# Two-deep buffers for memory attention and for the conv's second diagonals, with the conv eviction moved from ScalarE to VectorE

## The chip, the cores and the metric

The kernel runs on the 8 cores of one Trainium2 chip. Each core works alone on two of the 16 sequences of 2048 tokens; nothing passes between cores. The metric is device time in microseconds of the slowest core, as the median of several runs. The profile is one further execution, taken by the hardware profiler. Engines: TensorE (PE, with its weight loads PEld), VectorE (DVE), ScalarE (ACT), GpSimd (POOL), SyncE (SP, which issues DMAs here).

## The reference

Two layers, each x + RMSNorm(W_out(concat(branch, memory attention) * silu(gate))), all inputs of a layer read from one projection of RMSNorm(x). The branch of layer 0 is a chunked retention, that of layer 1 a causal depthwise convolution of 31 taps over 1536 channels. Cut to what the change touches:

```python
def conv_branch(proj, dw_w, dw_b, ln_g, ln_b):
    u, g, xq, gate = jnp.split(proj, [...], axis=-1)
    glu = u * jax.nn.sigmoid(g)
    y = lax.conv_general_dilated(glu, dw_w[:, None, :], window_strides=(1,),
        padding=[(CONV_WIDTH - 1, 0)], feature_group_count=BRANCH_WIDTH, ...) + dw_b
    y = jax.nn.silu(layernorm(y, ln_g, ln_b))
    return y, xq, gate

def memory_attention(xq, mem_k, mem_v):          # 4 heads of 128, 256 memory tokens
    scores = einsum('bshd,bmhd->bhsm', q, mem_k) * (XATTN_HEAD_DIM ** -0.5)
    p = softmax(scores, axis=-1)
    return einsum('bhsm,bmhd->bshd', p, mem_v)
```

## The kernel before

A core goes through its two sequences in groups of T = 512 tokens, eight groups in all, and puts each group through layer 0 and then layer 1. Activations stay in SBUF: in layer 1 features lie on the partitions and the 512 tokens along the free dimension. Weights come in blocks of 1 MB through three rotating buffers (`WS`).

There is no scheduler. Each `P.op` appends one operation (which may be several instructions) to the program; `finish` gives each engine its operations in the order in which they were appended. An operation waits for the last writer of all that it reads and for writer and readers of all that it writes, by named keys such as `ps6` (a PSUM bank) or `diagA`; the waits stand ahead of its first instruction, and the engine does nothing behind them until they are met. So the order in which the Python code appends operations is the order of each engine.

Layer 1 runs: norm and transposes; the input projection with the gated product `gluT`; the queries `xqT` and the gates `yT` (`feature_major_blocks`, whose last activations run on ScalarE, L604); then the **conv stage**; then the statistics of the layer norm (ScalarE makes bf16 copies and squares, L919 and L921, TensorE sums them by a matrix of ones); the normalised and gated conv output; the memory attention; the output projection.

The conv stage takes 12 blocks (`cb`) of 128 channels. A tap is a 128x128 matmul with a diagonal matrix of that tap's weights, over a window of `gluT` shifted by the tap, and all 31 taps add up in PSUM bank 6 or 7 in turn. The diagonals are made anew for each block: VectorE makes taps 0 to 15 into `diagA` (`fda`, L883: 16 instructions), ScalarE taps 16 to 30 into `diagB` (`fdb`, L893: 15 instructions). TensorE runs the 16 matmuls of `fca` (L900), then the 15 of `fcb` (L908). ScalarE evicts the bank with the bias into `convT` (L911). There is one `diagA` and one `diagB`, so each is filled again only when its matmuls are done.

`mem_attn` runs in both layers, so 16 times in all. For each of four heads: two score matmuls into banks 0 and 1, two exponentials on ScalarE (L537) into `pT`, two matmuls with the memory values into bank 2, two with ones into bank 3 for the softmax's sums, and on VectorE a reciprocal of bank 3 (L542), the product of bank 2 with it (L543) and the product with the gate (L545). All matmuls outside the conv and the transposes go through the helper `mm_group` and stand under its line 499. `out_proj` follows: its matmuls wait for all 16 chunks of `yT`.

Of the kernel before, what the change touches and what calls it, by code (L numbers as in the profile page):

```python
# [23 lines left out]
T = NCH * 128  # L24
# [180 lines left out]
def build_program(nseq, seqlen, layers=(0, 1)):  # L205
# [32 lines left out]
    with ExitStack() as st:  # L238
        P = Prog(nc, st)
# [9 lines left out]
        def a16(off_bytes, shape):  # L249
            n = int(np.prod(shape))  # L250
            ap = arena[:, off_bytes // 2: off_bytes // 2 + n]
            return ap
# [4 lines left out]
        KB = 1024  # L257
# [11 lines left out]
        convT = a32(0, [12 * T]).rearrange("p (c t) -> p c t", c=12)  # L269
# [7 lines left out]
        zb = [a32(38 * KB + i * 2 * KB, [T]) for i in range(2)]  # L277
        ab = [a16(42 * KB + i * KB, [T]) for i in range(2)]
        diagA = a16(44 * KB, [16 * 128]).rearrange("p (j c) -> p j c", j=16)
        diagB = a16(48 * KB, [16 * 128]).rearrange("p (j c) -> p j c", j=16)  # L280
        ARENA_KEYS = []

        xqT = P.sb("xqT", [128, 4, T], BF16)
        yT = P.sb("yT", [128, 16, T], BF16)
        pT = [P.sb(f"pT{i}", [128, T], BF16) for i in range(2)]
        rinv = P.sb("rinv", [128, T], F32)
        ontT = P.sb("ontT", [128, 12, 128], BF16)
        xtmp = P.sb("xtmp", [128, T], F32)
        state = P.sb("state", [128, NH, DV], F32)
        state_bf = P.sb("state_bf", [128, NH, DV], BF16)  # L290
        gluT = P.sb("gluT", [128, 12, T + 32], BF16)
        ident = P.sb("ident", [128, 128], BF16)
        ones = P.sb("ones", [128, 128], BF16)
        identf = P.sb("identf", [128, 128], F32)
# [7 lines left out]
        dw = P.sb("dw", [128, 12, CW], F32)  # L302
        dwb = P.sb("dwb", [128, 12], F32)
# [8 lines left out]
        memv = P.sb("memv", [128, 2, 512], BF16)  # L312
# [5 lines left out]
        def bank(i):  # L318
            return psum[:, i, :]
# [82 lines left out]
        for g in range(ng):  # L402
            ang, red, r = rtmp
            P.dve(lambda e, g=g: e.tensor_tensor(
                out=ang[:], in0=posf[:, g * NCH:(g + 1) * NCH].unsqueeze(2).broadcast_to([128, NCH, 64]),
                in1=invf[:].unsqueeze(1).broadcast_to([128, NCH, 64]), op=ALU.mult),
                reads=["posf", "invf"], writes=["rt0"])
            for which, shift in ((1, 0.0), (0, math.pi / 2)):
                def f_red(e, shift=shift):
# [19 lines left out]
                P.act(lambda e, which=which: e.activation(out=rope[:, which], in_=red[:], func=AF.Sin),  # L429
                      reads=["rt1"], writes=[f"rope{which}"])  # L430
            P.act(lambda e: e.mul(out=rope[:, 2], in_=rope[:, 1], mul=-1.0), reads=["rope1"], writes=["rope2"])
            P.dma("sp", "ropest", lambda e, g=g: e.dma_start(
                out=rope_s[:, :, g * NCH:(g + 1) * NCH, :].rearrange("w p c d -> p w c d"), in_=rope[:]),
# [60 lines left out]
        def mm_group(out_ap, pairs, reads, wkey):  # L494
            def f(e):
                ins = None
                n = len(pairs)
                for i, (l, r) in enumerate(pairs):
                    ins = e.matmul(out_ap, lhsT=l, rhs=r, start=(i == 0), stop=(i == n - 1))  # L499
                return ins  # L500
            P.pe(f, reads=reads, writes=[wkey])
# [28 lines left out]
        def mem_attn():  # L530
            sc = 128.0 ** -0.5
            for hd in range(4):
                for mc in range(2):
                    bk = mc
                    mm_group(bank(bk), [(memkT[:, hd, mc * 128:(mc + 1) * 128], xqT[:, hd, :])],
                             ["memkT", "xqT"], f"ps{bk}")
                    P.act(lambda e, mc=mc, bk=bk: e.activation(out=pT[mc][:], in_=bank(bk), func=AF.Exp, scale=sc),  # L537
                          reads=[f"ps{bk}"], writes=[f"pT{mc}"])
                mm_group(bank(2), [(memv[:, mc, hd * 128:(hd + 1) * 128], pT[mc][:]) for mc in range(2)],
                         ["memv", "pT0", "pT1"], "ps2")  # L540
                mm_group(bank(3), [(ones[:], pT[mc][:]) for mc in range(2)], ["ones", "pT0", "pT1"], "ps3")
                P.dve(lambda e: e.reciprocal(out=rinv[:], in_=bank(3)), reads=["ps3"], writes=["rinv"])  # L542
                P.dve(lambda e: e.tensor_tensor(out=xtmp[:], in0=bank(2), in1=rinv[:], op=ALU.mult),  # L543
                      reads=["ps2", "rinv"], writes=["xtmp"])
                P.dve(lambda e, hd=hd: e.tensor_tensor(out=yT[:, 12 + hd, :], in0=xtmp[:], in1=yT[:, 12 + hd, :],  # L545
                                                        op=ALU.mult),
                      reads=["xtmp", f"yT{12 + hd}"], writes=[f"yT{12 + hd}"])

        def wo_prefetch(L):
            if L == 0:  # L550
# [44 lines left out]
        def feature_major_blocks(nblk, first_mc, silu):  # L595
            for b in range(nblk):
                w, wk = w_next()
                for s in range(4):
                    bk = IPB[(b * 4 + s) % len(IPB)]
                    mm_group(bank(bk), [(w[:, k, s * 128:(s + 1) * 128], hT[:, k, :]) for k in range(8)],  # L600
                             [wk] + hT_keys, f"ps{bk}")
                    mc = first_mc + 4 * b + s
                    if silu:
                        P.act(lambda e, mc=mc, bk=bk: e.activation(out=yT[:, mc, :], in_=bank(bk), func=AF.Silu),  # L604
                              reads=[f"ps{bk}"], writes=[f"yT{mc}"])
                    else:
                        P.act(lambda e, mc=mc, bk=bk: e.activation(out=xqT[:, mc, :], in_=bank(bk), func=AF.Copy),
                              reads=[f"ps{bk}"], writes=["xqT"])
                w_issue()
# [241 lines left out]
        def layer1(gi, gs, tok0):  # L851
# [4 lines left out]
            for i in range(3):  # L856
                wu, ku = w_next()
                wg, kg = w_next()
                for s in range(4):
                    cb = 4 * i + s  # L860
# [12 lines left out]
                w_issue()  # L873
            feature_major_blocks(1, 0, False)
            feature_major_blocks(4, 0, True)
            for cb in range(12):
                bk = 6 + (cb % 2)

                def fda(e, cb=cb):
                    ins = None  # L880
                    for j in range(16):
                        if True:
                            ins = e.tensor_scalar(out=diagA[:, j, :], in0=identf[:], scalar1=dw[:, cb, j:j + 1], scalar2=None,  # L883
                                                  op0=ALU.mult)
                        else:
                            ins = e.activation(out=diagA[:, j, :], in_=ident[:], func=AF.Copy, scale=dw[:, cb, j:j + 1])
                    return ins
                P.op("dve", fda, reads=["ident", "identf", "dw"], writes=["diagA"])

                def fdb(e, cb=cb):  # L890
                    ins = None
                    for j in range(15):
                        ins = e.activation(out=diagB[:, j, :], in_=ident[:], func=AF.Copy, scale=dw[:, cb, 16 + j:17 + j])  # L893
                    return ins
                P.act(fdb, reads=["ident", "dw"], writes=["diagB"])

                def fca(e, cb=cb, bk=bk):
                    ins = None
                    for j in range(16):
                        ins = e.matmul(bank(bk), lhsT=diagA[:, j, :], rhs=gluT[:, cb, j:j + T], start=(j == 0), stop=False)  # L900
                    return ins
                P.pe(fca, reads=["diagA", f"glu{cb}", "gluhist"], writes=[f"ps{bk}"])

                def fcb(e, cb=cb, bk=bk):
                    ins = None
                    for j in range(15):
                        k = 16 + j
                        ins = e.matmul(bank(bk), lhsT=diagB[:, j, :], rhs=gluT[:, cb, k:k + T], start=False, stop=(j == 14))  # L908
                    return ins
                P.pe(fcb, reads=["diagB", f"glu{cb}", "gluhist"], writes=[f"ps{bk}"])  # L910
                P.act(lambda e, cb=cb, bk=bk: e.activation(out=convT[:, cb, :], in_=bank(bk), func=AF.Identity,  # L911
                                                           bias=dwb[:, cb:cb + 1]),
                      reads=[f"ps{bk}", "dwb"], writes=[f"conv{cb}"])
            P.act(lambda e: e.activation(out=gluT[:, :, 0:30], in_=gluT[:, :, T:T + 30], func=AF.Copy),
                  reads=[f"glu{cb}" for cb in range(12)] + ["gluhist"], writes=["gluhist"])
# [110 lines left out]
```

How the kernel before makes its waits and increments, by code:

```python
                def body(eng, stream=stream, fin=fin):  # L164
                    for waits, fn, inc in stream:
                        for s, v in waits.items():
                            eng.wait_ge(sems[s], v)
                        ins = fn(eng)
                        if inc is not None:
                            if isinstance(ins, (list, tuple)):
                                for x in ins:
                                    x.then_inc(sems[inc[0]], inc[1])
                            else:
                                ins.then_inc(sems[inc[0]], inc[1])
                    if fin:
                        for s, v in fin.items():
                            eng.wait_ge(sems[s], v)
```

## Time and profile before

| | |
|---|---|
| median of 3 runs | 5146.73 us (5143.94 to 5176.5) |
| the profiled execution, device time | 5137.94 us |
| its span on the slowest core (core 5) | 5136.4 us |
| spans of the eight cores | 5008.9 to 5136.4 us |
| TensorE matmuls busy | 3164.1 us, 62% of the span |
| ScalarE busy | 1752.2 us, 34% |
| VectorE busy | 1674.9 us, 33% |

A row of the timeline is one instruction, or a run of equal ones: its start in us from the span's start, how long it (or the run) took, engine, line, operation, what it writes and reads, how many; in brackets how long the engine had idled before it and what ended that. Matmuls are pipelined, so the busy time of one row of matmuls reaches a little into the next. In a row of a group the columns are busy time in all and mean of one in ns, then the idle time ahead of it and what ended it.

### The profile page before, as it was taken

How to read it: one execution, taken by the hardware profiler on the slowest of the kernel's cores; microseconds unless marked ns; L12 is line 12 of the kernel's file. 1: busy time of each engine (PE TensorE's matmuls, PEld its weight loads, DVE VectorE, ACT ScalarE, POOL GpSimd, SP SyncE). 2: the span in 40 equal slices, each digit the busy share in tenths (PEclk: the TensorE clock that was granted, in tenths of full speed). 3: DMA queues.
4: the chain of work that ended last, by engine and by line, in shares of the span. 5: the costliest groups of instructions: out<-in, count | busy, mean ns of one | idle time of the engine just before them, and what ended most of it. 6: DMA issues, size and time to landing. Idle time of an engine off the chain costs nothing.

```text
span 5136.4 us, 44486 instructions; the slowest of 8 cores (5008.9 to 5136.4 us)
## 1 busy us (share of the span) xinstructions
PE 3164.1 (62%) x14048; PEld 1431.6 (28%) x14048; DVE 1674.9 (33%) x3779; ACT 1752.2 (34%) x4184; POOL 315.4 (6%) x350
## 2 busy tenths in 40 slices
PE   0074865658474784738737387374856568483884
PEld 0032322323132331323313232132322323132331
DVE  1134235232342324342243322434234232433224
ACT  0033352333423243333523335233342424423252
POOL 1010001000010000100001000010001000010000
PEclk9985987769786796959868598686977679695886
DMA  9993202202021111302013020120202111031101
GB/s 140 136 180 58 91 1 86 81 33 91 33 94 49 59 57 37 130 33 88 3 57 134 33 90 1 69 99 33 91 17 93 58 55 69 33 118 50 66 1 49
DMA packets 84518, 346.15 MB, mean 67 GB/s; under 512 B 6848, under 2 KB 47040, under 8 KB 56000
## 3 DMA queue, kind: packets, MB, share of 16 engines
q1 hardware_dynamic: 49744, 308.64, 17.0%
q0 software_dynamic: 34544, 34.67, 6.4%
q8 instruction: 117, 1.92, 0.2%
q14 instruction: 113, 0.93, 0.1%
HBM read 358.04 MB, written 54.53 MB: 80 GB/s over the span
## 4 chain that ended last, share of the span: by engine, by line
PE 52%; ACT 20%; DVE 14%; issue 9%; DMA 3%; POOL 2%; DVEq 0%; ACTq 0%; SPq 0%; POOLq 0%
PE psum L499 37%; PE psum L908 9%; ACT arena L893 8%; DVE rinv L542 4%; ACT junk L772 2%; ACT arena L797 2%; DMA WS<-win_s 2%; DVE state L748 2%; ACT arena L947 1%; DMA X<-x 1%; DVE arena L945 1%; ACT arena L911 1%; POOL small L784 1%; DVE arena L943 1%; PE psum L738 1%
## 5 line engine op out<-in xcount | busy, mean ns | idle before, releaser
L499 PE MATMUL psum<-hT,WS 128*128 128x512 bf16 (+1 forms) x4160 | 921.8, 385 | 44.6 <-DMA WS<-win_s 29.8
L883 DVE TENSOR_SCALAR arena<-identf,dw 128x128 bf16<-128x128 f32 x1536 | 309.7, 280 | 805.2 <-PE psum L900 804.9
L499 PEld LDWEIGHTS psum<-hT,WS 128*128 128x128 bf16 x4160 | 412.1, 99 | 551.1 <-issue 82.8
L908 PE MATMUL psum<-gluT,arena 128*128 128x512 bf16 x1440 | 437.9, 471 | 189.5 <-ACT arena L893 189.5
L499 PE MATMUL psum<-arena,yT 128*128 128x512 bf16 x2048 | 482.4, 401 | 84.9 <-DVE yT L545 84.9
L893 ACT ACTIVATE arena<-ident,dw 128x128 bf16<-128x128 bf16 x1440 | 431.9, 391 | 0.0
L499 PE MATMUL psum<-pT,memv 128*128 128x512 bf16 x128 | 64.5, 606 | 561.5 <-ACT pT L537 385.4
L499 PE MATMUL psum<-WS,hT 128*128 128x512 bf16 x1824 | 405.3, 385 | 0.0
L900 PE MATMUL psum<-gluT,arena 128*128 128x512 bf16 x1536 | 347.7, 378 | 0.0
L499 PEld LDWEIGHTS psum<-arena,yT 128*128 128x128 bf16 x2048 | 208.2, 102 | 365.8 <-issue 149.6
L908 PEld LDWEIGHTS psum<-gluT,arena 128*128 128x128 bf16 x1440 | 160.8, 116 | 465.1 <-issue 381.1
L571 ACT ACTIVATE junk<-psum 128x512 bf16<-128x512 f32 x128 | 76.6, 598 | 568.6 <-PE psum L499 568.6
L542 DVE RECIPROCAL rinv<-psum 128x512 f32<-128x512 f32 x64 | 214.9, 3358 | 130.8 <-PE psum L499 130.8
L499 PEld LDWEIGHTS psum<-WS,hT 128*128 128x128 bf16 x1824 | 181.2, 100 | 220.2 <-issue 12.9
L604 ACT ACTIVATE yT<-psum 128x512 bf16<-128x512 f32 x256 | 151.4, 598 | 254.6 <-PE psum L499 254.5
L911 ACT ACTIVATE arena<-psum,dwb 128x512 f32<-128x512 f32 x96 | 66.2, 689 | 472.1 <-PE psum L908 472.1
L664 ACT ACTIVATE arena<-psum,zs 128x192 bf16<-128x192 f32 (+2 forms) x320 | 100.4, 390 | 316.3 <-PE psum L499 316.3
L485 PE MATMUL psum<-ident,hb 128*128 128x128 bf16 x512 | 64.8, 307 | 231.2 <-ACT hb L477 220.0
L900 PEld LDWEIGHTS psum<-gluT,arena 128*128 128x128 bf16 x1536 | 148.9, 97 | 184.8 <-issue 2.5
L810 PE MATMUL psum<-ident,arena 128*128 128x128 bf16 x384 | 52.3, 308 | 236.0 <-ACT ontT L815 179.6
L499 PEld LDWEIGHTS psum<-pT,memv 128*128 128x128 bf16 x128 | 8.7, 104 | 614.3 <-issue 614.3
L692 DVE TENSOR_TENSOR arena<-psum,xi 128x1024 bf16<-128x1024 bf16 x32 | 39.2, 1225 | 430.2 <-PE psum L687 429.9
(114 smaller groups left out, 3340.3 us busy)
## 6 DMA issues: line engine op xcount, KB each, us to landing
WS<-win_s SPq DMA_DIRECT2D x184, 1024.0 KB, 4.9
arena<-wout_s SPq DMA_DIRECT2D x32, 2048.0 KB, 8.1
X<-x SPq DMA_DIRECT2D x32, 512.0 KB, 6.4
out<-X SPq DMA_DIRECT2D x32, 512.0 KB, 2.6
win_s<-ret_w_in POOLq DMA_DIRECT2D x12, 1024.0 KB, 108.1
win_s<-conv_w_in POOLq DMA_DIRECT2D x11, 1024.0 KB, 175.4
WS<-wkv_s SPq DMA_DIRECT2D x4, 1024.0 KB, 8.6
wout_s<-ret_w_out POOLq DMA_DIRECT2D x2, 2048.0 KB, 167.4
```

Of the source, the lines that this page charges most:

```text
L499: ins = e.matmul(out_ap, lhsT=l, rhs=r, start=(i == 0), stop=(i == n - 1))
L542: P.dve(lambda e: e.reciprocal(out=rinv[:], in_=bank(3)), reads=["ps3"], writes=["rinv"])
L604: P.act(lambda e, mc=mc, bk=bk: e.activation(out=yT[:, mc, :], in_=bank(bk), func=AF.Silu), reads=[f"ps{bk}"], writes=[f"yT{mc}"])
L664: ins = e.activation(out=Vb[:, c, lo:hi], in_=bank(bk)[:, lo - 512 * vb: hi - 512 * vb], func=AF.Copy, scale=zs[:, h:h + 1])
L748: ins = e.scalar_tensor_tensor(out=state[:, h, :], in0=state[:, h, :], scalar=cdec[h], in1=o, op0=ALU.mult, op1=ALU.add)
L772: ins = e.activation(out=junk[:, n * DV:(n + 1) * DV], in_=o, func=AF.Square, accum_out=sq[:, n:n + 1])
L797: ins = e.activation(out=ON[:, h * DV:(h + 1) * DV], in_=o, func=AF.Identity, scale=rs[:, n:n + 1], bias=nm[:, n:n + 1])
L883: ins = e.tensor_scalar(out=diagA[:, j, :], in0=identf[:], scalar1=dw[:, cb, j:j + 1], scalar2=None, op0=ALU.mult)
L893: ins = e.activation(out=diagB[:, j, :], in_=ident[:], func=AF.Copy, scale=dw[:, cb, 16 + j:17 + j])
L900: ins = e.matmul(bank(bk), lhsT=diagA[:, j, :], rhs=gluT[:, cb, j:j + T], start=(j == 0), stop=False)
L908: ins = e.matmul(bank(bk), lhsT=diagB[:, j, :], rhs=gluT[:, cb, k:k + T], start=False, stop=(j == 14))
L911: P.act(lambda e, cb=cb, bk=bk: e.activation(out=convT[:, cb, :], in_=bank(bk), func=AF.Identity, bias=dwb[:, cb:cb + 1]), reads=[f"ps{bk} ...
```

## The change

In the memory attention, heads 0 and 2 keep banks 0 to 3, and heads 1 and 3 get banks 4 to 7; the exponentials have four buffers in place of two, the reciprocals and the products two in place of one. In the conv stage `diagB` becomes two buffers, and the builder of the block after the current one is appended ahead of the current block's matmuls. The eviction of the conv bank with the bias moves from ScalarE to VectorE. `diagA` stays one buffer. The arena has room for the second `diagB`; the matmuls and their order are the same.

```diff
-        diagB = a16(48 * KB, [16 * 128]).rearrange("p (j c) -> p j c", j=16)
+        diagB2 = [a16((48 + 4 * i) * KB, [16 * 128]).rearrange("p (j c) -> p j c", j=16) for i in range(2)]
...
-        pT = [P.sb(f"pT{i}", [128, T], BF16) for i in range(2)]
+        pT = [P.sb(f"pT{i}", [128, T], BF16) for i in range(4)]
...
+        rinv2 = [rinv, P.sb("rinv_b", [128, T], F32)]
+        xtmp2 = [xtmp, P.sb("xtmp_b", [128, T], F32)]
...
             for hd in range(4):
+                par = hd % 2
+                b0 = 4 * par
+                pts = [pT[2 * par + mc] for mc in range(2)]
+                ptk = [f"pT{2 * par + mc}" for mc in range(2)]
+                ri, xt = rinv2[par], xtmp2[par]
                 for mc in range(2):
-                    bk = mc
+                    bk = b0 + mc
...
-                mm_group(bank(2), [(memv[:, mc, hd * 128:(hd + 1) * 128], pT[mc][:]) for mc in range(2)],
-                         ["memv", "pT0", "pT1"], "ps2")
+                mm_group(bank(b0 + 2), [(memv[:, mc, hd * 128:(hd + 1) * 128], pts[mc][:]) for mc in range(2)],
+                         ["memv"] + ptk, f"ps{b0 + 2}")
...
+            def build_b(cb):
+                dB = diagB2[cb % 2]
+
+                def fdb(e, cb=cb, dB=dB):
+                    ins = None
+                    for j in range(15):
+                        ins = e.activation(out=dB[:, j, :], in_=ident[:], func=AF.Copy, scale=dw[:, cb, 16 + j:17 + j])
+                    return ins
+                P.act(fdb, reads=["ident", "dw"], writes=[f"diagB{cb % 2}"])
+
+            build_b(0)
             for cb in range(12):
                 bk = 6 + (cb % 2)
+                dB = diagB2[cb % 2]
...
-                P.op("dve", fda, reads=["ident", "identf", "dw"], writes=["diagA"])
...
-                P.act(fdb, reads=["ident", "dw"], writes=["diagB"])
+                P.dve(fda, reads=["identf", "dw"], writes=["diagA"])
+                if cb + 1 < 12:
+                    build_b(cb + 1)
...
-                P.pe(fcb, reads=["diagB", f"glu{cb}", "gluhist"], writes=[f"ps{bk}"])
-                P.act(lambda e, cb=cb, bk=bk: e.activation(out=convT[:, cb, :], in_=bank(bk), func=AF.Identity,
-                                                           bias=dwb[:, cb:cb + 1]),
+                P.pe(fcb, reads=[f"diagB{cb % 2}", f"glu{cb}", "gluhist"], writes=[f"ps{bk}"])
+                P.dve(lambda e, cb=cb, bk=bk: e.tensor_scalar(out=convT[:, cb, :], in0=bank(bk), scalar1=dwb[:, cb:cb + 1],
+                                                              scalar2=None, op0=ALU.add),
                       reads=[f"ps{bk}", "dwb"], writes=[f"conv{cb}"])
```

VectorE's order around the conv stage before: the gated products of the input projection, then the diagonals of all 12 blocks (192 = 12 x 16 instructions) with nothing between them, then the layer norm's mean and variance.

```order
247 L489 TENSOR_TENSOR hT<-psum,gpre 128x8x128 x4
248 L869 TENSOR_TENSOR gluT<-psum,arena 128x512 x12
249 L883 TENSOR_SCALAR arena<-identf,dw 128x128 x192
250 L930 TENSOR_TENSOR arena<-arena 128x512
251 L931 SCALAR_TENSOR_TENSOR arena<-psum,arena 128x512
```

VectorE's order at the same place in the changed kernel, where L902 are the diagonals and L923 is the eviction of a bank with the bias:

```order
248 L877 TENSOR_TENSOR gluT<-psum,arena 128x512 x12
249 L902 TENSOR_SCALAR arena<-identf,dw 128x128 x16
250 L923 TENSOR_SCALAR arena<-psum,dwb 128x512
251 L902 TENSOR_SCALAR arena<-identf,dw 128x128 x16
252 L923 TENSOR_SCALAR arena<-psum,dwb 128x512
253 L902 TENSOR_SCALAR arena<-identf,dw 128x128 x16
```

The 12 evictions now stand on VectorE between the diagonals of one block and those of the next, each of them behind the last tap of its block.

ScalarE's order in the conv stage before: an eviction (L911) between the diagonals of each two blocks (L893).

```order
101 L607 ACTIVATE xqT<-psum 128x512 x4
102 L604 ACTIVATE yT<-psum 128x512 x16
103 L893 ACTIVATE arena<-ident,dw 128x128 x15
104 L911 ACTIVATE arena<-psum,dwb 128x512
105 L893 ACTIVATE arena<-ident,dw 128x128 x15
106 L911 ACTIVATE arena<-psum,dwb 128x512
```

ScalarE's order at the same place in the changed kernel (L890 are the diagonals, L926 the copy of the last 30 columns of `gluT` for the next group, L931 the first of the statistics):

```order
101 L615 ACTIVATE xqT<-psum 128x512 x4
102 L612 ACTIVATE yT<-psum 128x512 x16
103 L890 ACTIVATE arena<-ident,dw 128x128 x180
104 L926 ACTIVATE gluT<-gluT 128x12x30
105 L931 ACTIVATE arena<-arena 128x512
```

ScalarE now has the diagonals of all 12 blocks (180 = 12 x 15) in one run, with no eviction between.

## Rows read from the trace of the kernel before

**Rows 1.** Spans of the cores: span in us, mean granted TensorE clock.

```profile
core 3: 5021.2 us, clock 0.800
core 5: 5136.4 us, clock 0.780
```

**Rows 2.** Groups by line, core 5: the two halves of the conv on TensorE.

```profile
L908 PE MATMUL psum<-gluT,arena 128*128 128x512 bf16 x1440 | 437.9, 471 | 189.5 <-ACT arena L893 189.5
...
L900 PE MATMUL psum<-gluT,arena 128*128 128x512 bf16 x1536 | 347.7, 378 | 0.0
```

**Rows 3.** The 15 taps on core 3 (its L900 reads as core 5's).

```profile
L908 PE MATMUL psum<-gluT,arena 128*128 128x512 bf16 x1440 | 330.2, 381 | 186.7 <-ACT arena L893 186.7
```

**Rows 4.** Timeline of one conv block, core 5.

```profile
1243.48 3.62 PE L900 MATMUL psum<-gluT,arena 128*128 128x512 bf16 x16
1243.74 0.69 ACT L911 ACTIVATE arena<-psum,dwb 128x512 f32<-128x512 f32 x1 [5.44 <-PE psum L908]
1244.33 4.50 ACT L893 ACTIVATE arena<-ident,dw 128x128 bf16<-128x128 bf16 x15
1247.22 3.23 DVE L883 TENSOR_SCALAR arena<-identf,dw 128x128 bf16<-128x128 f32 x16 [7.30 <-PE psum L900]
...
1249.08 5.09 PE L908 MATMUL psum<-gluT,arena 128*128 128x512 bf16 x15 [1.98 <-ACT arena L893]
...
1254.01 3.62 PE L900 MATMUL psum<-gluT,arena 128*128 128x512 bf16 x16
```

**Rows 5.** Timeline of one conv block, core 3.

```profile
1263.33 3.62 PE L900 MATMUL psum<-gluT,arena 128*128 128x512 bf16 x16
...
1268.90 3.41 PE L908 MATMUL psum<-gluT,arena 128*128 128x512 bf16 x15 [1.95 <-ACT arena L893]
...
1272.15 3.62 PE L900 MATMUL psum<-gluT,arena 128*128 128x512 bf16 x16
```

**Rows 6.** Timeline of memory attention and the output projection's start, core 5.

```profile
1414.18 3.36 DVE L542 RECIPROCAL rinv<-psum 128x512 f32<-128x512 f32 x1 [1.43 <-PE psum L499]
...
1417.64 0.69 DVE L543 TENSOR_TENSOR xtmp<-psum,rinv 128x512 f32<-128x512 f32 x1
1418.44 0.69 DVE L545 TENSOR_TENSOR yT<-xtmp,yT 128x512 bf16<-128x512 f32 x1
...
1418.59 1.01 PE L499 MATMUL psum<-pT,memv 128*128 128x512 bf16 x2 [3.66 <-DVE xtmp L543]
...
1420.56 3.36 DVE L542 RECIPROCAL rinv<-psum 128x512 f32<-128x512 f32 x1 [1.43 <-PE psum L499]
1420.97 1.09 ACT L537 ACTIVATE pT<-psum 128x512 bf16<-128x512 f32 x2 [5.29 <-PE psum L499]
...
1432.14 30.27 PE L499 MATMUL psum<-arena,yT 128*128 128x512 bf16 x128 [5.31 <-DVE yT L545]
```

**Rows 7.** Waits, core 5: total us, times, longest.

```profile
PE psum L499 <- DVE xtmp L543: 176.1, 48, 4.0
```

**Rows 8.** Timeline of the weight loads at the output projection's start, core 5.

```profile
1432.52 0.15 PEld L499 LDWEIGHTS psum<-arena,yT 128*128 128x128 bf16 x1 [0.28 <-issue]
...
1436.79 0.15 PEld L499 LDWEIGHTS psum<-arena,yT 128*128 128x128 bf16 x1 [0.28 <-issue]
1437.21 24.70 PEld L499 LDWEIGHTS psum<-arena,yT 128*128 128x128 bf16 x115 [0.28 <-issue]
```

**Rows 9.** Groups by line and shape, core 5: VectorE operations on 128x512 fp32.

```profile
L543 DVE TENSOR_TENSOR xtmp<-psum,rinv 128x512 f32<-128x512 f32 x64 | 44.3, 692 | 7.0 <-DVE rinv L542 0.5
...
L934 DVE TENSOR_SCALAR arena<-arena 128x512 f32<-128x512 f32 x8 | 3.4, 426 | 0.8
```

**Rows 10.** Timeline, core 5: two VectorE instructions, the second needing nothing of the first's end.

```profile
1367.74 0.69 DVE L938 SCALAR_TENSOR_TENSOR arena<-arena 128x512 f32<-128x512 f32 x1 [2.11 <-ACT arena L937]
1368.35 0.69 DVE L943 TENSOR_TENSOR arena<-arena 128x512 f32<-128x512 f32 x1
```

**Rows 11.** Busy us of each engine, then granted clock (PEclk) in a memory attention, core 5.

```profile
1403.00:1432.00 29.00, 10.02 (x22) 2.66 (x22) 19.39 (x13) 5.92 (x10) 0.10 (x1) 0.50 0.16 65
```

More of the change, by code:

```diff
@@ L532, in mem_attn @@
             for hd in range(4):
+                par = hd % 2
[3 more added lines that the diff above has]
+                ri, xt = rinv2[par], xtmp2[par]
                 for mc in range(2):
-                    bk = mc
+                    bk = b0 + mc
                     mm_group(bank(bk), [(memkT[:, hd, mc * 128:(mc + 1) * 128], xqT[:, hd, :])],
                              ["memkT", "xqT"], f"ps{bk}")
-                    P.act(lambda e, mc=mc, bk=bk: e.activation(out=pT[mc][:], in_=bank(bk), func=AF.Exp, scale=sc),
-                          reads=[f"ps{bk}"], writes=[f"pT{mc}"])
@@ L539, in mem_attn @@
-                mm_group(bank(2), [(memv[:, mc, hd * 128:(hd + 1) * 128], pT[mc][:]) for mc in range(2)],
-                         ["memv", "pT0", "pT1"], "ps2")
[L541 to L544, printed above, removed]
@@ L545, in mem_attn @@
-                P.dve(lambda e, hd=hd: e.tensor_tensor(out=yT[:, 12 + hd, :], in0=xtmp[:], in1=yT[:, 12 + hd, :],
-                                                        op=ALU.mult),
-                      reads=["xtmp", f"yT{12 + hd}"], writes=[f"yT{12 + hd}"])
+                    P.act(lambda e, mc=mc, bk=bk, pts=pts: e.activation(out=pts[mc][:], in_=bank(bk), func=AF.Exp, scale=sc),
+                          reads=[f"ps{bk}"], writes=[ptk[mc]])
+                mm_group(bank(b0 + 2), [(memv[:, mc, hd * 128:(hd + 1) * 128], pts[mc][:]) for mc in range(2)],
+                         ["memv"] + ptk, f"ps{b0 + 2}")
@@ new lines, in mem_attn @@
+                mm_group(bank(b0 + 3), [(ones[:], pts[mc][:]) for mc in range(2)], ["ones"] + ptk, f"ps{b0 + 3}")
+                P.dve(lambda e, ri=ri, b0=b0: e.reciprocal(out=ri[:], in_=bank(b0 + 3)), reads=[f"ps{b0 + 3}"],
+                      writes=[f"rinv{par}"])
+                P.dve(lambda e, ri=ri, xt=xt, b0=b0: e.tensor_tensor(out=xt[:], in0=bank(b0 + 2), in1=ri[:], op=ALU.mult),
+                      reads=[f"ps{b0 + 2}", f"rinv{par}"], writes=[f"xtmp{par}"])
+                P.dve(lambda e, hd=hd, xt=xt: e.tensor_tensor(out=yT[:, 12 + hd, :], in0=xt[:], in1=yT[:, 12 + hd, :],
+                                                              op=ALU.mult),
+                      reads=[f"xtmp{par}", f"yT{12 + hd}"], writes=[f"yT{12 + hd}"])
@@ L881, in fda @@
                     for j in range(16):
[L882 to L886, printed above, removed]
-                    return ins
-                P.op("dve", fda, reads=["ident", "identf", "dw"], writes=["diagA"])
[L890 to L894, printed above, removed]
-                P.act(fdb, reads=["ident", "dw"], writes=["diagB"])
+                        ins = e.tensor_scalar(out=diagA[:, j, :], in0=identf[:], scalar1=dw[:, cb, j:j + 1], scalar2=None,
+                                              op0=ALU.mult)
+                    return ins
+                P.dve(fda, reads=["identf", "dw"], writes=["diagA"])
+                if cb + 1 < 12:
+                    build_b(cb + 1)
                 def fca(e, cb=cb, bk=bk):
@@ L902, in layer1, with fcb @@
                 P.pe(fca, reads=["diagA", f"glu{cb}", "gluhist"], writes=[f"ps{bk}"])
-                def fcb(e, cb=cb, bk=bk):
+                def fcb(e, cb=cb, bk=bk, dB=dB):
                     ins = None
@@ L907, in fcb @@
                         k = 16 + j
-                        ins = e.matmul(bank(bk), lhsT=diagB[:, j, :], rhs=gluT[:, cb, k:k + T], start=False, stop=(j == 14))
+                        ins = e.matmul(bank(bk), lhsT=dB[:, j, :], rhs=gluT[:, cb, k:k + T], start=False, stop=(j == 14))
                     return ins
-                P.pe(fcb, reads=["diagB", f"glu{cb}", "gluhist"], writes=[f"ps{bk}"])
-                P.act(lambda e, cb=cb, bk=bk: e.activation(out=convT[:, cb, :], in_=bank(bk), func=AF.Identity,
-                                                           bias=dwb[:, cb:cb + 1]),
+                P.pe(fcb, reads=[f"diagB{cb % 2}", f"glu{cb}", "gluhist"], writes=[f"ps{bk}"])
+                P.dve(lambda e, cb=cb, bk=bk: e.tensor_scalar(out=convT[:, cb, :], in0=bank(bk), scalar1=dwb[:, cb:cb + 1],
+                                                              scalar2=None, op0=ALU.add),
                       reads=[f"ps{bk}", "dwb"], writes=[f"conv{cb}"])
```

## The prediction

> **What bounds the kernel now.** I read the spans of the cores first. The time is that of the slowest core, and in the profiled execution this is core 5, some 115 us behind core 3, which is the next one [rows 1]. Then I read the groups by line for both cores, to see where the 115 us lie: the first 16 taps of the convolution (L900) cost both the same, the other 15 taps (L908) cost core 5 437.9 us and core 3 330.2 us, and TensorE idles ahead of them in both, waiting for ScalarE's line 893 [rows 2, 3]. Core 5 runs most of its 15-tap halves partly at the slow clock: that is its whole lag.
>
> The timeline of one conv block shows the loop that sets the pace. TensorE runs 16 taps (3.62 us). ScalarE evicts the previous block (0.69 us at 1243.74), builds 15 diagonals from 1244.33 (0.59 later) to 1248.83, and TensorE takes the other 15 taps at 1249.08, after 1.98 us of idling. VectorE meanwhile builds the 16 diagonals of the next block from 1247.22 to 1250.45, long before they are wanted at 1254.01, so line 883 is hidden today [rows 4]. A block takes 10.53 us there, and 8.82 us on core 3 where the clock holds [rows 4, 5]. The 1.71 us between are the slow matmuls: a row of 15 taps takes 5.09 us in place of 3.41 [rows 4, 5].
>
> Last the memory attention: per head, TensorE waits 3.66 us for VectorE's product (L543) to leave bank 2, and VectorE then waits 1.43 us for TensorE. A head takes 1420.56 − 1414.18 = 6.38 us [rows 6]. The wait occurs 48 times, three times in each of the 16 calls, 176.1 us in all [rows 7].
>
> **The change, part by part.**
>
> *Memory attention.* With two sets of banks, exponentials, inverses and products, TensorE no longer waits for the previous head's product. What remains per head on VectorE: the reciprocal, 3.46 us to the next start, the product, 0.80 to the next start, and the gating product, after which an instruction that needs nothing of it starts 0.61 us later (the pair of lines 938 and 943) [rows 6, 10]. That is 3.46 + 0.80 + 0.61 = 4.87 us. TensorE and ScalarE keep below it: from a head's first use of its exponentials (1418.59) to the next head's exponentials done (1420.97 + 1.09 = 1422.06) are 3.5 us [rows 6]. So VectorE sets the pace at 4.87, and 6.38 − 4.87 = 1.51 us are saved at three transitions of 16 calls: 1.51 × 48 = **72.5 us**. The first head's wait and the last head's end stay. The bounds are 0 (if something else paces the heads) and VectorE's busy time, 3.36 + 0.69 + 0.69 = 4.74 us a head [rows 6], which would save 79 us.
>
> *diagB in two buffers.* ScalarE can now build the 15 diagonals of the next block while the 15 taps of this one run. The 1.98 us wait for line 893 goes in all blocks but the first, whose diagonals still queue behind the gate's last activation. If nothing else changed, a block would be TensorE's own 3.62 + 3.41 less the 0.16 by which successive rows overlap, 6.87 us at the fast clock [rows 5].
>
> *The eviction goes from ScalarE to VectorE, and this decides.* VectorE runs its instructions in program order, and the order of the changed kernel is: 16 diagonals of block c, eviction of block c, 16 diagonals of block c+1. The eviction waits for the last tap of block c. Behind it are queued the diagonals of c+1, which until now were built during the 15 taps; and TensorE waits for these, since diagA is still a single buffer and the 16 taps come first. So VectorE's building moves from under the matmuls into the path, once a block. Step by step, from the last tap to the first tap of the next block:
> - release of VectorE: 1247.22 − 1247.10 = 0.12 us [rows 4];
> - the eviction, until the diagonals can start behind it. No row shows this operation. Below it lies a VectorE operation with one scalar on 512 fp32 elements of SBUF, 0.43 us, above it a product with one operand in PSUM, 0.69 us [rows 9]. It reads PSUM, so I take the upper, with 0.61 us to the next start [rows 10];
> - 16 diagonals: 3.23 us [rows 4];
> - release of TensorE: 0.25 us, as after ScalarE's diagonals (1248.83 to 1249.08) [rows 4].
>
> Sum 4.2 us of idle TensorE. At the fast clock a block would be 4.2 + 6.87 = 11.1 us. The Trainium skill bears on the eviction's price: "VectorE: DVE Perf Modes", The perf-mode tier table, caps fp32 reads of PSUM at one element per cycle, and its table of operation costs (section on the TRN2 errata) would give an estimate of (120 + 512) / 0.96 = 658 ns, near the row of 0.69; by the row of 0.43 the whole sum would be 0.26 × 88 = 23 us lower.
>
> *The clock.* The rows of the nearest like case are the output projection after its 5.31 us idle: its matmuls come every 0.427 us (512 columns at 1.2 GHz) from 1432.14 to 1437.21, about 12 of them, and every 0.216 us (2.4 GHz) after that [rows 6, 8]; in the stretch before, the granted clock was 0.50 [rows 11]. That costs 12 × 0.21 = 2.5 us. On core 5 even an idle of 1.98 us is often followed by eight slow matmuls, 1.71 us [rows 4]; the 108 us that its 15 taps cost more than core 3's are 63 such blocks of 96 [rows 2, 3]. A gap of 4.2 us in each block lies between the two in length, nearer the longer; I take 2.5 us, with 1.7 and 3.4 (16 slow matmuls) as bounds. The Trainium skill says the same in "TensorE: Matmul & The Clock Gate", HAM oscillation: a loop with an idle stretch in each turn falls back to the slow clock in each turn and pays again. The trace agrees on core 5 (0.427 us a matmul behind most gaps) and not on core 3.
>
> A block is thus 4.2 + 6.87 + 2.5 = **13.6 us**, against 10.0 (core 5) and 8.85 (core 3). A stage of 12 blocks: 8.8 for the first, as now, and 11 × 13.6, together 158.4 us; eight stages 1267 us. Before, by the groups, core 5: 347.7 + 437.9 + 189.5, less 96 overlaps of 0.16, is 960 us; core 3: 347.7 + 330.2 + 186.7 − 15 = 849 us [rows 2, 3]. So core 5 loses 307 us and core 3 418 us.
>
> *At the stage's end* ScalarE has no last eviction ahead of its statistics: −0.59 × 8 = −5 us [rows 4].
>
> *Sum.* Core 5: 5136.4 + 307 − 77.5 = 5366. Core 3: 5021.2 + 418 − 77.5 = 5362. All cores fall behind gaps now, so they draw level. With the 1.5 us that the execution has beyond its span (5137.94 in all), 5367 us: **5367**. The sum stands on that execution, 0.2% below the median of the three runs (5146.73).
>
> **Rivals.**
> 1. *The clock holds through the gaps* (the side of no change). Then a block is 11.1 us, a stage 130.9, eight 1047: core 5 5136.4 + 87 − 77.5 = 5146, core 3 5142. For it: on core 3 nearly all gaps of 1.95 us leave the clock up (330.2 us over 96 blocks is 3.44 a block) [rows 3, 5]. Against it: the gap doubles, and 5.31 us always lower it. It decides from this point: with less than 0.5 us lost per block the kernel ends below 1% slower (0.5 × 88 = 44 us); that is two or three slow matmuls in the mean. The Trainium skill's page on TensorE, under its remarks on loop structure, has a copy out of PSUM by VectorE leave the clock up where the next matmuls follow at once; here they don't, by 4.2 us.
> 2. *The change does what its words say*: the diagonals stay hidden and TensorE runs its blocks back to back, 6.9 us. A stage is 8.8 + 11 × 6.9 = 85, eight 677: core 5 at 5136.4 − 283 − 77.5 = 4776. This needs VectorE to build the next diagonals ahead of the eviction, which its order excludes.
> 3. *The clock never recovers inside a block*: 31 matmuls at 0.427 are 13.2, with the gap 17.4 us; eight stages 1602, and core 5 5136.4 + 642 − 77.5 = 5701. Against it: after 5.07 us of steady work the fast clock is back [rows 8].
>
> **How the numbers follow.** Forecast 0.82, rival 1 0.08, rival 2 0.02, rival 3 0.08. Only the forecast is likely, so the range is its own: 1.7 us lost per block and the eviction at 0.43 give 5367 − 0.8 × 88 − 23 = 5274; a memory attention that gains nothing gives 5367 + 72 = 5439, and 3.4 us lost per block 5367 + 0.9 × 88 = 5446. I give 5270 to 5440. About 1% is what a measurement of this kernel can tell from no change. Slower by over 1%: forecast and rival 3, 0.90; within 1%: rival 1, 0.08; faster: rival 2, 0.02.
>
> **What the profile of the changed kernel would show.** VectorE's eviction of the conv at 0.65 to 0.7 us; TensorE idle ahead of the 16 taps, about 4.2 us, 88 times, some 370 us, released by the diagonals on VectorE, and no wait for ScalarE's diagonals but at the first block; about 12 matmuls of 0.427 us at each block's start; conv blocks of 13.6 us on every core; spans of the eight cores within 1%; reciprocals of one attention call 4.87 us apart. The prediction is wrong if the blocks are near 11 us (rival 1), if TensorE doesn't wait for VectorE in the conv (rival 2), or if the reciprocals still stand 6.4 us apart.

## The result, and the profile after

| | before | changed |
|---|---|---|
| median of all executions, timed side by side | 5143.66 us | 5371.61 us |
| ratio, 95% interval | 1 | 1.0465 (1.0401 to 1.0529) |
| profiled execution, device time | 5137.94 us | 5366.68 us |
| span of core 5 / core 3 | 5136.4 / 5021.2 us | 5362.3 / 5365.1 us |

The kernel got 4.65% slower; 5367 us had been forecast, in a range of 5270 to 5440. In some executions of any of these kernels the cores of one die or of both show a lower granted clock and the time is some per cent longer; the ratios here and below leave those out, and a single time is that of one execution, as a rule the profiled one.

The spans of the cores after the change: three of the eight; the others lie between them.

```profile
core 2: 5352.9 us, clock 0.768
core 3: 5365.1 us, clock 0.768
...
core 5: 5362.3 us, clock 0.769
```

Core 5 no longer lags; the eight cores now end within 13 us of each other (before, core 5 was 115 us behind the next [rows 1]). The groups by line on core 5 (busy us, mean ns, idle ahead and its releaser), then two VectorE groups of the slowest core; L912 and L920 are the 16 and the 15 taps, L902 VectorE's diagonals, L923 the eviction:

```profile
L912 PE MATMUL psum<-gluT,arena 128*128 128x512 bf16 x1536 | 550.1, 536 | 364.1 <-DVE arena L902 364.1
...
L920 PE MATMUL psum<-gluT,arena 128*128 128x512 bf16 x1440 | 326.9, 378 | 28.2 <-ACT arena L890 15.1
```

```profile
L902 DVE TENSOR_SCALAR arena<-identf,dw 128x128 bf16<-128x128 f32 x1536 | 308.7, 280 | 0.0
...
L923 DVE TENSOR_SCALAR arena<-psum,dwb 128x512 f32<-128x512 f32 x96 | 72.1, 751 | 1170.8 <-PE psum L920 1170.8
```

Of the 189.5 us that TensorE waited for ScalarE's diagonals [rows 2] 15.1 are left, those of the eight first blocks; in their place stand 364.1 us of waiting for VectorE's. The slow matmuls moved from the 15 taps (437.9 us before on core 5, 326.9 now) to the 16 (347.7 before, 550.1 now). The timeline of a block, core 3:

```profile
1263.16 0.75 DVE L923 TENSOR_SCALAR arena<-psum,dwb 128x512 f32<-128x512 f32 x1 [38.75 <-PE psum L920]
1263.83 3.21 DVE L902 TENSOR_SCALAR arena<-identf,dw 128x128 bf16<-128x128 f32 x16
...
1267.19 6.20 PE L912 MATMUL psum<-gluT,arena 128*128 128x512 bf16 x16 [4.14 <-DVE arena L902]
1267.57 0.15 PEld L912 LDWEIGHTS psum<-gluT,arena 128*128 128x128 bf16 x1 [0.28 <-issue]
...
1272.26 0.15 PEld L912 LDWEIGHTS psum<-gluT,arena 128*128 128x128 bf16 x1 [0.28 <-issue]
```

In [rows 4] the diagonals of the next block began 0.12 us after the 16 taps and ran under the wait for ScalarE and the 15. Here they begin 0.67 us after the eviction, and it begins when the last tap is done: TensorE stands for 4.14 us, once in each of 88 transitions (4.14 x 88 = 364). Then the weight loads, one per matmul, come every 0.427 us from 1267.57 to 1272.26, 12 of them in this block.

The memory attention did what was asked of it. Reciprocals of one call, core 3 of the changed kernel:

```profile
1480.04 3.35 DVE L549 RECIPROCAL rinv_b<-psum 128x512 f32<-128x512 f32 x1
...
1484.90 3.35 DVE L549 RECIPROCAL rinv<-psum 128x512 f32<-128x512 f32 x1
...
1489.76 3.35 DVE L549 RECIPROCAL rinv_b<-psum 128x512 f32<-128x512 f32 x1
...
1494.95 15.33 PE L501 MATMUL psum<-arena,yT 128*128 128x512 bf16 x64 [8.65 <-DVE yT L553]
```

They stand 4.86 us apart (6.38 before [rows 6]), with no idle VectorE between. TensorE is done earlier and idles longer ahead of the output projection (8.65 us, 5.31 before), which costs nothing: VectorE's chain, which ends with the last product, is no longer than before, and e1 below shows the gain in the kernel's time.

### The profile page after: what moved, and what is told of

Same layout as the page of the kernel before. It is cut to its first block, busy times and chain, and to the rows that moved or that the text cites. A ratio compares the mean times of both kernels' runs of the same rounds, so it can differ in the third digit from the quotient of the medians.

```text
span 5365.1 us, 44422 instructions; the slowest of 8 cores (5352.9 to 5365.1 us)
## 1 busy us (share of the span) xinstructions
PE 3247.7 (61%) x14048; PEld 1444.4 (27%) x14048; DVE 1734.3 (32%) x3875; ACT 1689.0 (31%) x4088; POOL 315.2 (6%) x350
## 4 chain that ended last, share of the span: by engine, by line
PE 55%; DVE 20%; ACT 10%; issue 9%; DMA 3%; POOL 2%; DVEq 0%; SPq 0%; ACTq 0%; POOLq 0%
PE psum L501 33%; PE psum L912 10%; PE psum L920 6%; DVE arena L902 5%; DVE rinv L549 2%; DVE rinv_b L549 2%; ACT junk L780 2%; ACT arena L805 2%; DVE state L756 2%; DMA WS<-win_s 1%; ACT arena L959 1%; DMA X<-x 1%; DVE arena L957 1%; DVE arena L923 1%; POOL small L792 1%
## 5 line engine op out<-in xcount | busy, mean ns | idle before, releaser
L501 PE MATMUL psum<-hT,WS 128*128 128x512 bf16 (+1 forms) x4160 | 920.8, 384 | 43.0 <-DMA WS<-win_s 28.2
L912 PE MATMUL psum<-gluT,arena 128*128 128x512 bf16 x1536 | 554.5, 540 | 364.3 <-DVE arena L902 364.3
L890 ACT ACTIVATE arena<-ident,dw 128x128 bf16<-128x128 bf16 x1440 | 429.0, 387 | 656.8 <-PE psum L920 656.8
L923 DVE TENSOR_SCALAR arena<-psum,dwb 128x512 f32<-128x512 f32 x96 | 72.1, 751 | 1170.8 <-PE psum L920 1170.8
L912 PEld LDWEIGHTS psum<-gluT,arena 128*128 128x128 bf16 x1536 | 192.9, 130 | 724.5 <-issue 680.0
L920 PE MATMUL psum<-gluT,arena 128*128 128x512 bf16 x1440 | 326.8, 378 | 28.0 <-ACT arena L890 14.9
L902 DVE TENSOR_SCALAR arena<-identf,dw 128x128 bf16<-128x128 f32 x1536 | 308.7, 280 | 0.0
L920 PEld LDWEIGHTS psum<-gluT,arena 128*128 128x128 bf16 x1440 | 133.1, 97 | 221.6 <-issue 72.7
L877 DVE TENSOR_TENSOR gluT<-psum,arena 128x512 bf16<-128x512 f32 x96 | 66.4, 692 | 330.2 <-ACT arena L875 330.2
L652 POOL TENSOR_TENSOR arena<-arena 128x512 bf16<-128x512 f32 x128 | 162.6, 1271 | 142.8 <-DVE arena L649 142.7
```

Of the source, the lines that this page charges most:

```text
L652: P.pool(lambda e, c=c, t1=t1, t2=t2, dst=dst, col0=col0: e.tensor_tensor(out=dst[:, c, col0:col0 + 512], in0=t1, in1=t2, op=ALU.add), rea ...
L890: ins = e.activation(out=dB[:, j, :], in_=ident[:], func=AF.Copy, scale=dw[:, cb, 16 + j:17 + j])
L920: ins = e.matmul(bank(bk), lhsT=dB[:, j, :], rhs=gluT[:, cb, k:k + T], start=False, stop=(j == 14))
L923: P.dve(lambda e, cb=cb, bk=bk: e.tensor_scalar(out=convT[:, cb, :], in0=bank(bk), scalar1=dwb[:, cb:cb + 1], scalar2=None, op0=ALU.add), ...
```

## The experiments

The theory on trial: the loss comes from the place of the eviction in VectorE's order, ahead of the next block's diagonals; it is paid as idle TensorE and once more as slow matmuls; and the attention gains what it was counted for. The rivals: the loss comes from VectorE's added work; the slow matmuls have another cause; the parts don't add up.

### The two parts alone

First the kernel before with the attention's part of the change only, then the changed kernel with the attention of before.

```diff
 # e1: the kernel before
-                    bk = mc
+                    bk = b0 + mc          # and pT, rinv, xtmp of this head's parity, as in the change
 # e5: the changed kernel
-                    bk = b0 + mc
+                    bk = mc               # the attention as before
```

> The kernel before with only the memory attention of the change (two sets of banks, exponentials, inverses and products). Theory (the attention gains 1.5 us at 48 transitions, the conv loses everything): reciprocals 4.86 us apart, 70 to 75 us less than before, near 5070 us, conv stage as before with waits for ScalarE's diagonals. Rival (the attention's gain is given back at the output projection, whose idle ahead grows): within 1% of before, near 5143 us.

> The changed kernel with the memory attention of before: only the conv part of the change. Theory (the two parts add up): the conv alone loses all that the whole change loses and the 72 us that the attention gains, so 5371.6 + 72 = 5444 us, 1.058 of before. Rival (the parts overlap, by the clock that one leaves to the other): within 30 us of the whole change, 5340 to 5400 us.

The attention alone: ratio 0.9854 (0.9835 to 0.9872), 75 us of a median of 5132.49, with 72.5 forecast. The conv alone: 5450.74 us, and 5444.13 us in a second execution, 84 and 77 us above the whole change (5366.68), with 72 forecast; the two were not timed side by side, so this difference has no interval. Waits of the conv-only kernel (L906 are its 16 taps, L896 their diagonals, L545 the attention's product):

```profile
PE psum L906 <- DVE arena L896: 364.3, 88, 4.1
...
PE psum L501 <- DVE xtmp L545: 176.0, 48, 4.0
```

The wait of the attention is back as it was [rows 7], that of the conv as in the whole change. So far as this can tell the parts add up, and the rivals in both expectations are out.

### The order on VectorE, and the engine of the eviction

e2 leaves every instruction on its engine and only appends the next block's diagonals ahead of the eviction. e3 keeps the order and gives the eviction back to ScalarE.

```diff
 # e2
-                P.dve(fda, ...)                    # diagonals of block cb, ahead of its matmuls
...
+            build_a(0)                             # ahead of the loop
...
+                if cb + 1 < 12:
+                    build_a(cb + 1)                # the same diagonals, of the next block
                 P.dve(lambda e, ...: e.tensor_scalar(out=convT[:, cb, :], in0=bank(bk), ...))
 # e3
-                P.dve(lambda e, ...: e.tensor_scalar(out=convT[:, cb, :], in0=bank(bk), ...))
+                P.act(lambda e, ...: e.activation(out=convT[:, cb, :], in_=bank(bk), func=AF.Identity, ...))
```

> The changed kernel with one difference of order: VectorE's diagonals of the next block stand ahead of the eviction of this one; the eviction stays on VectorE. Theory (the order on VectorE is the loss): the diagonals run under the 15 taps again, TensorE waits about 0.35 us a block, the clock holds, a block takes 7.2 us in place of 13.6, a stage 88 us, and the kernel about 4820 us. Rival (the eviction costs because VectorE does it, by its own 0.75 us and by its load): blocks stay above 10 us and the kernel above 5100 us.

> The changed kernel with the eviction back on ScalarE, all else as changed. Theory: VectorE's order is free of the eviction, so a block takes 7.2 us (16 taps, release, 16 diagonals on the single diagA, release) and the kernel about 4825 us, the same as with the order mended. Rival (ScalarE with 4.4 us of diagonals and the eviction becomes the bound): its work for a block is 5.2 us, so it would have to delay the taps by waits, a block of 8 us or more and 4890 us or more.

e2: ratio to the kernel before 0.9372 (0.9304 to 0.9439), from executions of 4785.45, 4788.14 and 4842.33 us. e3: 0.9388 (0.9313 to 0.9463), from executions of 4791.21, 4794.27 and 4855.2 us. The timeline of e2's execution of 4842.33 us, core 4 (L914 and L922 the taps, L898 the diagonals, L927 the eviction):

```profile
1213.27 3.62 PE L914 MATMUL psum<-gluT,arena 128*128 128x512 bf16 x16
1213.54 0.75 DVE L927 TENSOR_SCALAR arena<-psum,dwb 128x512 f32<-128x512 f32 x1 [2.05 <-PE psum L922]
1217.00 3.22 DVE L898 TENSOR_SCALAR arena<-identf,dw 128x128 bf16<-128x128 f32 x16 [2.71 <-PE psum L914]
...
1217.04 3.40 PE L922 MATMUL psum<-gluT,arena 128*128 128x512 bf16 x15
...
1220.37 1.89 PE L914 MATMUL psum<-gluT,arena 128*128 128x512 bf16 x8
```

The same eviction of 0.75 us on the same engine, but the diagonals run under the 15 taps (1217.00 to 1220.22), and the block takes 1220.37 − 1213.27 = 7.10 us. A block of e3, core 5 (L912 the 16 taps, L902 the diagonals, L923 the eviction, now on ScalarE):

```profile
1206.62 3.62 PE L912 MATMUL psum<-gluT,arena 128*128 128x512 bf16 x16
1206.79 0.69 ACT L923 ACTIVATE arena<-psum,dwb 128x512 f32<-128x512 f32 x1 [2.04 <-PE psum L920]
...
1210.35 3.22 DVE L902 TENSOR_SCALAR arena<-identf,dw 128x128 bf16<-128x128 f32 x16 [3.88 <-PE psum L912]
...
1213.72 3.62 PE L912 MATMUL psum<-gluT,arena 128*128 128x512 bf16 x16
```

It takes 7.10 us too. So order alone turns 4.65% of loss into 6.3% of gain, and once VectorE's diagonals no longer stand behind the eviction, the eviction's engine makes no difference that these intervals tell (0.9372 and 0.9388). That is the theory, and the rival of VectorE's load is out. The forecast of 7.2 us a block is close, but not by its own sum: the wait of 0.35 us ahead of the 16 taps did not come (0.9 us in all on core 4); instead 0.3 us appeared between the two rows of taps, on which more below.

### What the clock adds

e4 fills the gap: 16 matmuls into a bank that nothing reads, behind each block's taps but the last's.

```diff
+                if cb + 1 < 12:
+                    def ffill(e, cb=cb):
+                        for j in range(16):
+                            ins = e.matmul(bank(2), lhsT=ident[:], rhs=gluT[:, cb, j:j + T], start=(j == 0), stop=(j == 15))
+                        return ins
+                    P.pe(ffill, reads=["ident", f"glu{cb}", "gluhist"], writes=["ps2"])
```

> The changed kernel with 16 matmuls added behind each block but the last, into a bank that nothing reads, while TensorE would wait for the diagonals. They take 3.5 us at the fast clock, less than the gap of 4.1 us, and change nothing of the output. Theory (a gap of 4.1 us costs itself and, by the clock, 2.5 us more): the clock holds, a block is 11.0 us, the kernel 88 x 2.6 = 230 us faster than the changed one, near 5140 us, about the time before. Rival (the slow matmuls come from something else than the idling): blocks stay at 13.6 us or get longer by the filler, 5370 us or more.

5180.97 us, 186 us below the changed kernel (184 to 213 us core by core), with 1408 matmuls more; ratio to the kernel before 1.0133 (1.0078 to 1.0189). Groups and timeline, core 1 (L927 is the filler, L930 the eviction):

```profile
L912 PE MATMUL psum<-gluT,arena 128*128 128x512 bf16 x1536 | 349.8, 380 | 58.4 <-DVE arena L902 58.4
L920 PE MATMUL psum<-gluT,arena 128*128 128x512 bf16 x1440 | 328.9, 380 | 27.3 <-ACT arena L890 14.1
```

```profile
1246.60 3.62 PE L927 MATMUL psum<-gluT,ident 128*128 128x512 bf16 x16
...
1246.87 0.75 DVE L930 TENSOR_SCALAR arena<-psum,dwb 128x512 f32<-128x512 f32 x1 [7.43 <-PE psum L920]
1247.54 3.21 DVE L902 TENSOR_SCALAR arena<-identf,dw 128x128 bf16<-128x128 f32 x16
...
1250.90 3.62 PE L912 MATMUL psum<-gluT,arena 128*128 128x512 bf16 x16 [0.68 <-DVE arena L902]
...
1254.66 3.40 PE L920 MATMUL psum<-gluT,arena 128*128 128x512 bf16 x15
...
1262.21 3.62 PE L912 MATMUL psum<-gluT,arena 128*128 128x512 bf16 x16 [0.68 <-DVE arena L902]
```

VectorE's chain is the same and as long, yet the 16 taps are back at 3.62 us: with TensorE kept busy the taps no longer come at 0.427 us (349.8 us for the 16 taps here, 557.4 on core 1 of the changed kernel). The granted clock, last column but two, is 1.00 (2.4 GHz) from 1240 to 1360 us here, and 0.75 in the mean in a like stretch of the changed kernel, core 3:

```profile
1240.00:1360.00 120.00, 111.45 (x500) 46.89 (x498) 38.83 (x171) 40.97 (x138) 0.00 (x0) 1.00 0.00 1
```

```profile
1263.00:1405.00 142.00, 94.97 (x313) 34.75 (x313) 42.71 (x187) 45.53 (x153) 0.00 (x0) 0.75 0.00 0
```

So the slow matmuls come from the idling, and the loss has two shares: 364 us of idle TensorE and some 200 us of slow matmuls (by the 16 taps on core 3, 554.5 us busy against 347.7 before, 207 us). That is less than the 230 us expected: a block here takes 1262.21 − 1250.90 = 11.31 us and not 11.0, since 0.3 us lie between the two rows of taps, so 13.66 − 11.31 = 2.35 us a block are won and not 2.6. The two shares aren't independent of each other, as the next experiment shows.

### A longer gap

e6 does each eviction twice.

```diff
                 P.dve(lambda e, ...: e.tensor_scalar(out=convT[:, cb, :], in0=bank(bk), ...))
+                P.dve(lambda e, ...: e.tensor_scalar(out=convT[:, cb, :], in0=bank(bk), ...))
```

> The changed kernel with each eviction on VectorE done twice, which lengthens the gap ahead of the 16 taps by 0.67 us (4.14 to 4.8 us) and nothing else. The sum of the prediction (a gap, the taps, about 12 slow matmuls) has a block grow by 0.67 to 14.3 us and the kernel by 88 x 0.67 = 59 us, to 5430 us. Rival (the number of slow matmuls is not fixed: in the changed kernel's rows the blocks settle at 13.65 us on all eight cores, whatever they start with, so the gap may grow at the cost of slow matmuls): blocks stay near 13.7 us and the kernel within 15 us of 5372 us.

5376.67 us: 10 us more than the changed kernel, where the sum of the prediction gives 59, and more still by the gap that it really made: 5.00 us, 0.86 x 88 = 76 us in all, since the second eviction starts 0.86 us behind the first and not 0.67. Two more executions took 5373.59 and 5391.84 us, 7 and 25 us more; none of these was timed side by side with the changed kernel. Core 0 of e6, timeline (L923 and L926 are the two evictions) and group, then the same group on core 0 of the changed kernel (records of 32 of the 1536 matmuls are missing in both traces):

```profile
1260.86 0.75 DVE L923 TENSOR_SCALAR arena<-psum,dwb 128x512 f32<-128x512 f32 x1 [38.77 <-PE psum L920]
1261.72 0.75 DVE L926 TENSOR_SCALAR arena<-psum,dwb 128x512 f32<-128x512 f32 x1
...
1265.75 5.63 PE L912 MATMUL psum<-gluT,arena 128*128 128x512 bf16 x16 [5.00 <-DVE arena L902]
```

```profile
L912 PE MATMUL psum<-gluT,arena 128*128 128x512 bf16 x1504 | 485.7, 490 | 444.1 <-DVE arena L902 439.7 <-issue 3.5
```

```profile
L912 PE MATMUL psum<-gluT,arena 128*128 128x512 bf16 x1504 | 547.9, 539 | 369.9 <-DVE arena L902 364.3 <-issue 5.1
```

The gap grew by 439.7 − 364.3 = 75 us, and the 16 taps became faster by 547.9 − 485.7 = 62 us. By the starts of the matmuls, 7.6 of a block come at 0.427 us in place of 11.2 (mean over all cores, step between the two rows left out), and the median block takes 13.67 to 13.73 us on the eight cores in place of 13.65 to 13.66. The sum "gap plus a fixed number of slow matmuls" is refuted by this; of the two forecasts the rival is the one that came near.

### Back to back

e7 takes e2's idea to its end: `diagA` in two buffers, the first block's diagonals ahead of the gates' activations, and all 31 taps in one operation.

```diff
+        diagA2 = [diagA, P.sb("diagA_b", [128, 16, 128], BF16)]
...
+            build_a(0)
+            build_b(0)
             feature_major_blocks(1, 0, False)
...
+                    build_a(cb + 1)
                     build_b(cb + 1)
...
-                P.pe(fca, reads=["diagA", f"glu{cb}", "gluhist"], writes=[f"ps{bk}"])
...
-                P.pe(fcb, reads=[f"diagB{cb % 2}", f"glu{cb}", "gluhist"], writes=[f"ps{bk}"])
+                P.pe(fc, reads=[f"diagA{cb % 2}", f"diagB{cb % 2}", f"glu{cb}", "gluhist"], writes=[f"ps{bk}"])
```

> The changed kernel with diagA in two buffers as well, VectorE's diagonals of the next block ahead of the eviction, the first block's diagonals on ScalarE ahead of the gate's activations, and all 31 taps as one operation with one wait at its head. Theory: TensorE no longer waits in the conv, nor between the 16 and the 15 taps, where the runs with the order mended start 0.3 us late (3.77 from the first to the second row, 16 x 0.2165 = 3.46); a block is 31 x 0.2165 = 6.71 us, a stage 80.7 in place of 86, about 40 us less than with the order mended alone, near 4785 us. Rival (the 0.3 us belong to the matmuls, or VectorE's 3.9 and ScalarE's 4.5 us a block get in the way): 4825 us or more.

> The same kernel as the back-to-back one, timed in more rounds for an interval. Theory: blocks of 6.70 us on every undisturbed core, spans near 4722 us, device time near 4738 us, ratio to the kernel before 0.92. Rival (the order mended alone already gives all there is): ratio 0.935 or more.

> The same kernel as the one with the eviction back on ScalarE, timed on the same chip as the back-to-back one. Theory: blocks of 7.10 us, device time near 4793 us, ratio to the kernel before 0.933, some 55 us above the back-to-back one (88 x 0.40 = 35 us for the blocks, 8 x 2.3 = 18 us for the first blocks). Rival: within 20 us of the back-to-back one.

e7's fastest execution took 4737.93 us; no ratio came of this timing. It is 47 us below the forecast of 4785. That forecast took 40 us off some 4825 us for the order alone, where e2's and e3's fastest executions took 4785 and 4791, and it left out the wait of each stage's first block, which e7's edit also removes. e8, the same kernel, gave 0.9234 (0.9189 to 0.9279) and 4738.38 us; e9, e3's kernel beside it on one chip, 0.9347 (0.9303 to 0.9392) and 4792.85 us, 54 us more with 55 expected. Timeline of e8, core 6 (L916 and L919 the taps, L922 the eviction, L897 the diagonals):

```profile
1197.91 3.62 PE L916 MATMUL psum<-gluT,arena 128*128 128x512 bf16 x16
...
1198.18 0.75 DVE L922 TENSOR_SCALAR arena<-psum,dwb 128x512 f32<-128x512 f32 x1 [2.82 <-PE psum L919]
1198.85 3.21 DVE L897 TENSOR_SCALAR diagA_b<-identf,dw 128x128 bf16<-128x128 f32 x16
...
1201.37 3.41 PE L919 MATMUL psum<-gluT,arena 128*128 128x512 bf16 x15
...
1204.61 3.62 PE L916 MATMUL psum<-gluT,diagA_b 128*128 128x512 bf16 x15
```

A block takes 1204.61 − 1197.91 = 6.70 us and TensorE doesn't idle in it. This version beats both kernels, by 7.7% the one before.

## Why the prediction was right, point by point

- **The new wait.** Forecast: the eviction ahead of the diagonals puts VectorE's building into the path, 88 waits, some 370 us. Measured: 88 waits, 364 us, and e2 shows by order alone that this is the cause.
- **The gap's terms.** 0.12 + 0.61 + 3.23 + 0.25 = 4.2 forecast; 4.14 measured. The eviction takes 0.751 us, above the bound taken (0.69) and the 0.65 to 0.7 that the profile was to show, with 0.67 to the next start; TensorE's release takes 0.15 and not 0.25, and the two errors nearly cancel. The row of 0.43, an operation on SBUF, would have misled. The Trainium skill's "VectorE: DVE Perf Modes" (table of operation costs in the section on the TRN2 errata) gave 658 ns as an estimate; that pointed to the right one of the two rows and is 0.09 us short of the measured 0.751.
- **The clock.** 12 slow matmuls a block were taken from the output projection's start, 2.5 us. Measured: 11.2 in the mean, and (554.5 − 347.7) / 88 = 2.35 us on core 3. e4 shows that idling causes them. That the number comes so near is partly luck. e6 shows that it depends on the gap's length. And the row that it was taken from was no clean case: the granted clock was 0.50 already through the attention ahead of the output projection [rows 11], where TensorE had idled for 45.5 us before its first product (1360.3 to 1405.8 us, core 5), so that row doesn't show that "5.31 us always lower it". The changed kernel shows it for 4.14 us: the 15 taps ahead of a gap come at 0.216 us, the first taps behind it at 0.427. The Trainium skill's "TensorE: Matmul & The Clock Gate" (HAM oscillation) names the pattern, and the rows agree: slow matmuls behind every gap, on every core. The idling ahead of the attention's products, core 5 of the kernel before:

```profile
1405.83 1.01 PE L499 MATMUL psum<-pT,memv 128*128 128x512 bf16 x2 [45.53 <-ACT pT L537]
```

- **The block.** 4.2 + 6.87 + 2.5 = 13.6 forecast, 13.66 measured as 4.14 + 7.17 + 2.35. The taps' own 6.87 were 0.3 too small: the second row of taps starts 0.3 us late (3.77 us from the first row's start in e2 and e4, 16 x 0.2165 = 3.46 in e8), which lay under the wait for ScalarE before and was not seen. The clock's term, 0.15 too large, and the gap's, 0.06 too large, made up for two thirds of it: here luck helped too.
- **The stage.** 1267 us on eight stages forecast; by the groups on core 5, 550.1 + 364.1 + 326.9 + 28.2 = 1269. Core 5 lost 309 us there (307 forecast).
- **The stage's end.** 5 us less forecast; TensorE's wait there for the first of the statistics went from 1.84 to 1.26 us in each of the eight stages, 4.6 us.
- **The attention.** 72.5 us forecast, 75 by e1, and 4.86 us between reciprocals where 4.87 was worked out.
- **The sum.** Core 5 went from 5136.4 to 5362.3 (5366 forecast), core 3 from 5021.2 to 5365.1 (5362 forecast). That the slowest core's lag would vanish was part of it: core 5, which set the time before, lost 226 us, the other seven 334 to 353. The range, though, ends at 5440, below the 5446 that its own bound on the slow matmuls gives.
- **The rivals.** Rival 1, the clock holds, is what e4 makes: 5167 to 5218 us and not 5146; the 0.3 us between the rows of taps are 26 us of that. Rival 2, blocks back to back, is what e7 makes of the idea: 4738 us. Rival 3 didn't occur: the fast clock was back within every block, whose length is 13.66 us and not 17.4.

## What to carry to other kernels

Where operations of an engine run in the order in which they were written, a second buffer for one input does nothing for the other: ask of each moved instruction what stands behind it, and who waits for that. On such an engine an eviction belongs behind the production of the next tile's operands, not ahead of it; here that one exchange was worth over 10% of the kernel's time. Moving the eviction back to ScalarE won as much, and with the order right its engine made no measurable difference. And an idle TensorE in each turn of this loop was paid twice, as idle time and as slow matmuls behind it.

## What the hardware showed unexpectedly

- A longer gap can be nearly free. From 4.14 to 5.00 us of idling per block the kernel lost 7 to 25 us and not 76, as fewer matmuls behind it were slow (7.6 and not 11.2 per block). Why the block's length stays at 13.66 to 13.7 us isn't shown by these runs.
- Two runs of matmuls into the same PSUM bank, issued as two operations, stand 0.3 us further apart than one run (3.77 and 3.46 us). By the kernel's rule the second operation waits for the first, as its key `ps6` or `ps7` is written by both. In e8, one operation, the 0.3 us are gone; that it is this wait, and not another of that kernel's edits, is argued from the order and not tried alone. The waits of e2, core 4, name it only in part, 16 times with 2.4 us:

```profile
PE psum L922 <- PE psum L914: 2.4, 16, 0.2
```
